# The first eight gate blocks of a gated-branch layer as two chunks of seven half-size products

**Profiler page.** How to read it: one execution, slowest core, us unless ns; L and a number is a source line. 1 busy time by engine, 2 the same in 40 slices (tenths; PEclk the granted TensorE clock), 3 DMA queues, 4 the chain that set the end, 5 groups by cost and what they waited for, 6 DMA issues and landing times.

```text
span 851.0 us, 10213 instructions
## 1 busy us (share of the span) xinstructions
PE 817.7 (96%) x3981; PEld 452.9 (53%) x3981; DVE 406.2 (48%) x879; ACT 193.0 (23%) x400; POOL 115.4 (14%) x102
## 2 busy tenths in 40 slices
PE   7999999999999999999999999999999979899994
PEld 6445466655674544555555555688544544344441
DVE  3229655566254532656657667652322682322221
ACT  4212256300010103232322323000012221111120
POOL 1000000000027620010110110111200002122212
PEclk9999999999999999999999999999999998999998
DMA  8972020200043304336225361502161559999944
GB/s 288 365 256 100 0 99 0 101 25 2 2 141 132 123 1 149 123 99 201 72 101 172 100 222 51 198 1 99 76 270 75 198 229 415 394 384 383 347 127 59
DMA packets 56120, 131.49 MB, mean 155 GB/s; under 512 B 8599, under 2 KB 17512, under 8 KB 51970
## 3 DMA queue, kind: packets, MB, share of 16 engines
q1 hardware_dynamic: 51890, 120.53, 39.1%
q0 software_dynamic: 3600, 8.15, 4.2%
q10 hardware_dynamic: 576, 2.10, 0.6%
HBM read 124.18 MB, written 10.49 MB: 158 GB/s over the span
## 4 chain that ended last, share of the span: by engine, by line
PE 91%; DVE 3%; DMA 2%; SPq 2%; issue 1%; ACT 1%; POOL 0%; POOLq 0%; DVEq 0%
PE ps L639 86%; PE ps L642 5%; DMA arena<-in_w_in 1%; DMA out<-arena,half_of 1%; SPq L516 1%; ACT arena L1397 1%; DVE arena L2297 0%; SPq L519 0%; DVE arena L2169 0%; DVE arena L2278 0%; DVE arena L1729 0%; SPq L511 0%; POOL out L2496 0%; DVE arena L2280 0%; SPq L515 0%
## 5 line engine op out<-in xcount | busy, mean ns | idle before, releaser
L639 PE MATMUL ps<-arena 128*128 128x512 f32 (+9 forms) x3162 | 730.0, 432 | 11.9 <-ACT arena L1397 3.1
L639 PEld LDWEIGHTS ps<-arena 128*128 128x128 f32 (+4 forms) x3162 | 362.3, 164 | 334.6 <-issue 310.9
L1397 ACT ACTIVATE arena<-ps 128x512 f32<-128x512 f32 (+5 forms) x132 | 55.5, 446 | 240.3 <-PE ps L639 150.3
L2470 POOL TENSOR_TENSOR arena<-arena 128x512 f32<-128x512 f32 x24 | 31.7, 1321 | 273.1 <-DVE arena L1850 216.1
L2434 POOL TENSOR_TENSOR stat<-stat,mhalf 128x1 f32<-128x1 f32 (+2 forms) x20 | 23.2, 1160 | 313.2 <-DVE stat L1647 252.6
L642 PEld LDWEIGHTS ps<-tab,arena 128*128 128x128 f32 x428 | 48.9, 143 | 30.6 <-issue 26.1
L642 PE MATMUL ps<-tab,arena 128*128 128x128 f32 x428 | 58.3, 276 | 2.9 <-PE ps L639 0.9
L1486 ACT ACTIVATE arena<-ps 128x512 f32<-128x512 f32 x24 | 14.3, 597 | 131.6 <-PE ps L639 131.6
L1818 DVE SCALAR_TENSOR_TENSOR arena<-arena,cond 128x512 f32<-128x512 f32 x56 | 42.6, 760 | 2.3 <-PE ps L642 0.6
L1850 DVE SCALAR_TENSOR_TENSOR arena<-arena,ps 128x512 f32<-128x512 f32 x24 | 16.5, 687 | 52.4 <-ACT arena L1486 52.1
L1988 DVE TENSOR_REDUCE stat<-ps 128x1 f32<-128x768 f32 (+2 forms) x32 | 27.4, 855 | 24.8 <-PE ps L639 24.3
(11 more groups left out here) (204 smaller groups left out, 451.7 us busy)
## 6 DMA issues: line engine op xcount, KB each, us to landing
arena<-in_moe_w SPq DMA_DIRECT2D x32, 1024.0 KB, 17.0
arena<-in_mod_w SPq DMA_DIRECT2D x24, 1024.0 KB, 5.3
arena<-in_w_in SPq DMA_DIRECT2D x12, 2048.0 KB, 9.5
arena<-in_moe_w SPq DMA_DIRECT2D x32, 512.0 KB, 15.5
arena<-in_w_out SPq DMA_DIRECT2D x2, 2048.0 KB, 8.3
arena<-in_x SPq DMA_DIRECT2D x4, 512.0 KB, 5.7
arena<-in_w_in SPq DMA_DIRECT2D x4, 512.0 KB, 10.9
arena<-in_w_branch SPq DMA_DIRECT2D x4, 512.0 KB, 9.5
```

Source lines behind the costliest of these rows:

```text
L639: return nc.tensor.matmul(o, l, r, start=start, stop=stop, skip_group_check=True)
L1397: return A_(o, i, ACT.Copy)
L2470: G.tensor_tensor(merged[:, ft, :], merged[:, ft, :], x, ALU.add).then_inc(merged_add, 1)
```

**Starting point.**

| | before |
|---|---|
| device time, median of 3 (lowest to highest) | 851.23 us (850.18 to 852.03) |
| the profiled execution's own time / its span | 852.83 us / 851.0 us |
| granted TensorE clock, mean | 0.989 of full speed |
| TensorE busy | 817.7 us, 96% of the span |
| VectorE busy | 406.2 us, 48% |
| ScalarE busy | 193.0 us, 23% |
| GpSimd busy | 115.4 us, 14% |
| chain that ended last, by engine | TensorE 91%, VectorE 3%, DMA 2% |

**Reference program.**

```python
aq, ak, av, fu, cq, ck, cv, gq, gfw, gbw, gi, gg, gate = jnp.split(h @ w_in, IN_SPLITS, axis=-1)

def merge_branches(branches, gate, w_branch, w_out):
    gates = jnp.split(jax.nn.sigmoid(gate), N_BRANCH, axis=-1)
    merged = gates[0] * (branches[0] @ w_branch[0])
    for b in range(1, N_BRANCH):
        merged = merged + gates[b] * (branches[b] @ w_branch[b])
    return merged @ w_out
```

**Change tried.** The first eight blocks take the path of the last eight: two chunks of four blocks, each seven half-size products (P1, P2, P6, P7, P5, P3, P4, of eight 128x256 matmuls each) with the four branch projections (b0 to b3) between them. VectorE now forms S and T sums and takes the products ahead of, between and behind the normalisation of queries and keys, whose helper is split into `squares` (which asks GpSimd for the root) and `normed` (which waits for it). The stages of the Fourier mix stand at other places between the products. On ScalarE a tanh over a pair of blocks replaces a tanh per block. Some scratch regions move. The old chunks 0 and 1 become 2 and 3, with the same order of work. The bodies of `gated_of`, `take_product` and the weight sums move up in the file.

```diff
 PLAIN_GATES = 24
-CHUNKS = 2
+EARLY = 2
+CHUNKS = 4
+FIRST_GATE = [0, 4, PLAIN_GATES, PLAIN_GATES + 4]
 FILLS = [("P", 1), ("P", 2), ("P", 6), ("P", 7), ("P", 5), ("P", 3), ("b", 0), ("b", 1), ("P", 4), ("b", 2), ("b", 3)]
 PARTS = [(i, sub) for i, (kind, _) in enumerate(FILLS) for sub in range(4 if kind == "P" else 2)]
-SUMS = ["S1", "S2", "T1", "T2", "S3", "T3", "T4", "S4"]
+SUMS = ([("T1", 0), ("T2", 0), ("S1", 0), ("S2", 0), ("T3", 0), ("S3", 0), ("T4", 0), ("S4", 0)]
+        + [(x, 1) for x in ("S1", "S2", "S3", "S4")]
+        + [(x, 2) for x in ("S1", "S2", "T1", "T2", "S3", "T3", "T4", "S4")]
+        + [(x, 3) for x in ("S1", "S2", "S3", "S4")])
+FILL_BANKS = [[6, 7, 0, 1, 6, 7, 0, 1, 6, 7, 0], [1, 6, 7, 0, 1, 6, 0, 1, 7, 6, 5],
+              [6, 7, 0, 1, 6, 7, 0, 1, 6, 7, 0], [1, 6, 7, 0, 1, 6, 7, 0, 1, 6, 7]]
...
-            pe.wait_ge(pj_done, len(groups))
-            gate_rows(0, 0, 4)
+            gate_parts(0, 0, 4)
             pe.wait_ge(yG_ready, XT)
             for j in range(2):
                 turn_y(j, 2 + 2 * j)
+            gate_parts(0, 4, 20)
             pe.wait_ge(yT_ready, 2)
-            gate_rows(0, 4, KD)
-            for g in range(1, 4):
-                gate(g)
-
             pe.wait_ge(fold_ready, 1)
             for s in range(2):
                 for ft in range(2):
@@ -966,6 +989,7 @@
                     for ft in range(2):
                         last = mm(ps[0:1, 3, ft * P:(ft + 1) * P], fuT[:, ft, HALF:HALF + 1], tab[:, DFT:DFT + P], True, True)
                 last.then_inc(fgc_done, 1)
+            gate_parts(0, 20, 32)
             pe.wait_ge(gcs_ready, 2)
             pe.wait_ge(dft_in, 48)
             for ft in range(2):
@@ -975,8 +999,8 @@
                 for s in range(2):
                     last = mm(ps[:, 3 + 2 * ft, 0:HALF + 1], gcs[:, s, ft * 256 + P:(ft + 1) * 256], dftL[:, 1, s, :], s == 0, s == 1)
                 last.then_inc(yF_done, 1)
-            for g in range(4, 7):
-                gate(g)
+            gate_parts(0, 32, 36)
+            gate_parts(1, 0, 28)
...
             pe.wait_ge(qkT_ready, 7)
-            pe.wait_ge(th_ready, 7)
-            pe.wait_ge(gm_ready, 7)
+            pe.wait_ge(gm_ready, 6)
             scores(0)
-            gate(7)
+            gate_parts(1, 28, 36)
...
             for j in range(2):
                 take_y(j, 2 + 2 * j)
-            for g in range(4):
-                tanh(g)
+            def tanh_pair(c, pair):
+
+                act.wait_ge(product_read, products_read(c, (3, 4)[pair]))
+                x = pair_th[pair].rearrange("p j n -> p (j n)")
+                A_(x, x, ACT.Tanh, scale=0.5).then_inc(th_ready, 1)
+
+            tanh_pair(0, 0)
             for s in range(2):
                 act.wait_ge(fgc_done, s + 1)
                 if s == 0:
                     copy(gcM[0:1].rearrange("p a n -> p (a n)"), ps[0:1, 3, 0:2 * P])
                 copy(gcs[:, s, :], ps[:, 2 + 2 * s, :]).then_inc(gcs_ready, 1)
+            tanh_pair(0, 1)
             for ft in range(2):
                 act.wait_ge(yF_done, ft + 1)
                 copy(eL[:, ft, :], ps[:, 2 + 2 * ft, 0:HALF + 1]).then_inc(eL_ready, 1)
-            for g in range(4, 7):
-                tanh(g)
+            tanh_pair(1, 0)
...
+            def gated_of(c, j):
+
+                dve.wait_ge(th_ready, pair_done(c, j // 2))
+                dve.wait_ge(gate_mm, fills_done(c, "b", j))
+                x = pair_th[j // 2][:, j % 2, :]
+                V.scalar_tensor_tensor(merged[:, 4 * c + j, :] if c < EARLY else x, x, 1.0, ps[:, fill_bank(c, FILLS.index(("b", j))), :], ALU.add, ALU.mult).then_inc(gm_ready, 1)
+
+            def take_product(c, p):
+
+                dve.wait_ge(gate_mm, fills_done(c, "P", p))
+                if c or p != 1:
+                    dve.wait_ge(product_read, products_read(c, p) - 1)
+                x = ps[:, fill_bank(c, FILLS.index(("P", p))), :]
+                ta = ta_of[c]
+                x2, ta2, tb2 = (y.rearrange("p (j n) -> p j n", j=2) for y in (x, ta, tb))
+                first, second = pair_th
+                if p == 1:
+                    last = V.tensor_copy(ta, x)
+                elif p == 2:
+                    if c == 1:
+                        dve.wait_ge(gm_ready, 2)
+                    if c == 3:
+                        dve.wait_ge(merged_add, PLAIN_GATES - 8 + 2)
+                    last = V.tensor_tensor(first[:, :, 0:HW], ta2, x2, ALU.add)
+                elif p == 6:
+                    last = V.tensor_tensor(ta, ta, x, ALU.add)
+                elif p == 7:
+                    last = V.tensor_tensor(tb, ta, x, ALU.add)
+                elif p == 5:
+                    if c == 1:
+                        dve.wait_ge(gm_ready, 4)
+                    if c >= EARLY:
+                        dve.wait_ge(merged_add, FIRST_GATE[c] - 8)
+                    V.tensor_tensor(second[:, :, HW:CW], tb2, x2, ALU.add)
+                    last = V.tensor_tensor(ta, ta, x, ALU.add)
+                elif p == 3:
+                    last = V.tensor_tensor(first[:, :, HW:CW], ta2, x2, ALU.add)
+                else:
+                    last = V.tensor_tensor(second[:, :, 0:HW], tb2, x2, ALU.subtract)
+                last.then_inc(product_read, 1)
+
+            low, high = slice(0, HW), slice(HW, CW)
+            B11, B12, B21, B22 = (hT[:, k, n] for k in (slice(0, HK), slice(HK, KD)) for n in (low, high))
+
+            def weight_parts(c):
+
+                w = ring[:, gates[FIRST_GATE[c]][3] % RING]
+                return [w[:, k, m] for m in (low, high) for k in (slice(0, HK), slice(HK, KD))]
+
+            def first_weight_sums(c):
+
+                n = gates[FIRST_GATE[c]][3]
+                A11, _, A21, A22 = weight_parts(c)
+                S1, S2 = Ssum[c]
+                dve.wait_ge(ring_in[n % RING], ring_value(n))
+                if c == 1:
+                    dve.wait_ge(gate_mm, fills_done(0, "P", 5))
+                    dve.wait_ge(sum_ready, sums_ready(0, "S4"))
+                V.tensor_tensor(S1, A21, A22, ALU.add).then_inc(sum_ready, 1)
+                dve.wait_ge(sum_ready, sums_ready(c, "S1"))
+                V.tensor_tensor(S2, S1, A11, ALU.subtract).then_inc(sum_ready, 1)
+
+            def third_weight_sum(c):
+
+                A11, _, A21, _ = weight_parts(c)
+                V.tensor_tensor(A21, A11, A21, ALU.subtract).then_inc(sum_ready, 1)
+
+            def fourth_weight_sum(c):
+
+                A12 = weight_parts(c)[1]
+                dve.wait_ge(gate_mm, fills_done(c, "P", 2))
+                dve.wait_ge(sum_ready, sums_ready(c, "S4") - 1)
+                V.tensor_tensor(A12, A12, Ssum[c][1], ALU.subtract).then_inc(sum_ready, 1)
+
+            def token_sum(c, i):
+
+                T = Tsum[c]
+                if i == 1:
+                    last = V.tensor_tensor(T[1], B12, B11, ALU.subtract)
+                elif i == 2:
+                    dve.wait_ge(sum_ready, sums_ready(c, "T1"))
+                    last = V.tensor_tensor(T[2], B22, T[1], ALU.subtract)
+                elif i == 3:
+                    last = V.tensor_tensor(T[3], B22, B12, ALU.subtract)
+                else:
+                    dve.wait_ge(sum_ready, sums_ready(c, "T2"))
+                    last = V.tensor_tensor(T[4], T[2], B21, ALU.subtract)
+                last.then_inc(sum_ready, 1)
...
+                if t < 2:
+                    token_sum(0, t + 1)
+                if t == 2:
+                    first_weight_sums(0)
...
-            for t in range(7):
-                if t < NT:
-                    dve.wait_ge(pj_done, min(27 + t, len(groups)))
-                    X = qk[:, t]
-                    sq = nsq.rearrange("p (h e) -> p h e", e=HD)
-                    link(V.tensor_tensor(sq, X, X, ALU.mult))
-                    link(V.tensor_reduce(stat[:, 40:52], sq, AX.X, ALU.add))
-                    rsqrt(stat[:, 40:52], stat[:, 40:52], 1.0 / HD)
-                    link(V.tensor_tensor(X, X, stat[:, 40:52].unsqueeze(2).broadcast_to([P, 12, HD]), ALU.mult))
-                    V.tensor_tensor(X, X, gain12[:, :, :], ALU.mult).then_inc(qk_norm, 1)
-                gated(t)
-                if t == 3:
-                    for ft in range(2):
-                        unfold(ft)
+            def squares(t):
+
+                dve.wait_ge(pj_done, min(27 + t, len(groups)))
+                sq = nsq.rearrange("p (h e) -> p h e", e=HD)
+                link(V.tensor_tensor(sq, qk[:, t], qk[:, t], ALU.mult))
+                link(V.tensor_reduce(stat[:, 40:52], sq, AX.X, ALU.add))
+                ask_root(stat[:, 40:52], stat[:, 40:52], 1.0 / HD)
+
+            def normed(t):
+
+                X = qk[:, t]
+                dve.wait_ge(root_done, roots[0])
+                link(V.tensor_tensor(X, X, stat[:, 40:52].unsqueeze(2).broadcast_to([P, 12, HD]), ALU.mult))
+                V.tensor_tensor(X, X, gain12[:, :, :], ALU.mult).then_inc(qk_norm, 1)
+
```

(235 more changed lines are left out.)

28 lines of the change are left out of this document (9 added, 19 removed).

**Predicted.** TensorE was taken to bound the kernel between 254 and 320 us. From 851.2, less 6.6 for products and 1.4 for waits, plus 2.0 for late copies, it predicted 845.2 us, between 842.3 and 849.5.

**After the run.** About level: a run takes 0.18% less time than it did.

The changed kernel takes 849.39 us (median of 20, 847.33 to 852.08) against 851.25 us (849.44 to 852.14): a ratio of 0.9982, 95% interval 0.9974 to 0.9989. It is faster by about 1.9 us in the medians, where 6 were forecast. The time fell inside the range of 842.3 to 849.5 us by 0.1 us; the size of the gain did not come.

The account below looks back on a forecast made before the run.

Parts of the forecast that it names:

- The saving on TensorE: TensorE, 254 to 320 us: 6.6 us less for smaller products and up to 1.4 us for waits covered.
- products of fewer columns: First two gate chunks: 32 products of 512 columns become 56 of 256, 27.7 to 24.4 us each, 6.6 us in all.
- two short waits: TensorE's waits of 0.74 and 0.69 us now lie behind products it can run: up to 1.4 us gained.
- The cost of the order: VectorE's fixed order, with `normed(2)` ahead of the fifth product and the tanh, makes copies 1 to 3 us late; 2 us subtracted.
- one stop, at the copies: Behind the fourth product TensorE wants ScalarE's copy of the Fourier result, which comes 1 to 3 us late.
- VectorE and GpSimd also slow each other: Sums beside rotary work slow each other, as a 2.17 us sum beside GpSimd shows, making the copy later; no separate size.
- strongest counter-case: Every sum at 2.17 us, normalisations wait for stretched rotaries, TensorE stalls over 10 us: about 854 us; slower given 0.09.
- busy share of VectorE: VectorE, busy under half of the stretch, gets some 26 us more; the work fits, but its order is fixed.

**Why the prediction was right in kind and wrong in size.**

**The main cause.** The change saves about 8 us of TensorE's time, and most of it goes back into two waits of 2.83 and 2.58 us that the new order of work on VectorE makes. With the same instructions on VectorE in another order, in which the late reads of products and the first two gate multiplies stand ahead of the normalisation that each had stood behind (the reordered kernel), the kernel took 844.96 us where the kernel before took 851.73 (ratio 0.9923, 0.9908 to 0.9937), against a ratio of 0.9982 (0.9974 to 0.9989) for the change as it is.

**The saving on TensorE was right.** The prediction took off 6.6 us for products of fewer columns, and 1.4 us for two short waits that would be covered. In the profile after, four half-size products took 13.98 us, 3.5 each, and both short waits were gone. In the reordered kernel the stretch from the first gate product to the first transposes of attention probabilities took 79.8 us (248.82 to 328.61) against 86.9 before (249.07 to 335.97), 7.1 less with one wait of 1.12 us left in it: 8.2 without that wait, for 8.0 forecast. The first and last line of that stretch, before and then in the reordered kernel:

```profile
249.07 3.70 PE L639 MATMUL ps<-arena 128*128 128x512 f32 x8 [0.47 <-ACT arena L1397]
...
335.97 1.50 PE L642 MATMUL ps<-tab,arena 128*128 128x128 f32 x12 [0.15 <-PE ps L639]
```

```profile
248.82 3.69 PE L666 MATMUL ps<-arena 128*128 128x256 f32 x16 [0.57 <-ACT arena L1420]
...
328.61 1.50 PE L669 MATMUL ps<-tab,arena 128*128 128x128 f32 x12 [0.15 <-PE ps L666]
```

**The cost of the order was the term that was mis-sized.** The prediction named the mechanism: the normalisation of the third query and key tile, which waits for GpSimd's root, stands ahead of the read of the fifth product and of the tanh, and the copies of the Fourier result stand behind the tanh. It put 2 us on it; the trace shows 5.4. It looked for one stop, at the copies, and there are two: the fourth product already waits for the bank of the fifth (2.83 us), and the copies come late once more (2.58 us). But the copies alone set where TensorE goes on. Without the first wait the second would have been about 5.4 us long (an estimate, the sum of the two), so it is the lateness of the copies that was put too low. The trace has 9.5 us from the start of this normalisation, right behind its root, to the end of the copies (276.25 to 285.76 us): 1.9 for the two multiplies of the normalisation, 1.2 for the read of the fifth product, 3.5 for the squares of the next tile, 0.7 for the read of the third product, 2.3 for the tanh and the copies. The squares of the next tile, which stand between the two reads, are not among the steps that the prediction names.

VectorE and GpSimd also slow each other, as the prediction feared. Where a sum or square with two inputs and a rotary operation ran at the same time, one of the two or both took longer: up to 2.05 us for a rotary operation where 0.99 is usual, 1.42 for a sum where 1.22 is usual, and 1.72 us for the first of those squares, which took 0.95 in the kernel with one read moved:

```profile
257.90 2.05 POOL L2544 TENSOR_TENSOR arena<-arena,rope 128x384 f32<-128x384 f32 x1
...
259.62 1.42 DVE L1934 TENSOR_TENSOR arena<-arena 128x1024 f32<-128x1024 f32 x1
260.03 1.86 POOL L2545 TENSOR_TENSOR arena<-arena 128x384 f32<-128x384 f32 x1
...
279.31 1.72 DVE L1991 TENSOR_TENSOR arena<-arena 128x768 f32<-128x768 f32 x1
...
280.17 1.72 POOL L2543 TENSOR_TENSOR arena<-arena,rope 128x384 f32<-128x384 f32 x1
```

The square at 279.31 us and the rotary operation beside it (280.17) took 1.72 us each; in the kernel with one read moved the square took 0.95 us beside a rotary operation that took 1.65. How much of the 5.4 us this makes is not shown: the third tile's root was ready at 276.2 us, and at 276.6 in the kernel before.

**A step was missing: the clock.** The prediction put nothing on TensorE's clock. After the two waits the granted clock stood at 0.50 until about 292 us. With the waits as long as before but filled with products of no use, it stayed at 1.00, and the second half of the Fourier stage with two branch projections took 8.82 us in place of 11.87: 3.05 us in that execution. The execution that was profiled was the slowest of 20, at 852.08 us; in the median the filled kernel gained only 0.7 us on the changed one (ratios 0.9974 and 0.9982, whose intervals overlap), so what the clock costs in a usual execution is not settled.

**The sum, corrected.** 851.25 - 8.0 for products and short waits + 5.4 for the two new waits is about 848.7, where 849.39 was measured. The 0.7 us that are left are as much as the filled kernel gained, but that gain is not clear of the noise, so this part of the sum stays open. In the profiled execution the stretch from the first gate product to the first transposes came to 87.4 us (248.94 to 336.33), 0.5 longer than before: -8.0 + 5.4 + 3.05 is 0.45. That the time still lies inside the range, by 0.1 us, is luck: the sum with the 3.05 us of the profiled execution would give about 851.7.

**What the strongest counter-case said.** It was a stall of over 10 us through GpSimd and a time of 854 us. It did not happen, but a stall through GpSimd, of 5.4 us, is what took most of the gain.

**A wait of this kind moves before it goes.** With one read moved ahead of the normalisation the wait at the fourth product vanished and the next grew to 3.69 us (ratio to before 0.9994, 0.9985 to 1.0003). With two moved, both vanished and one of 5.71 us appeared at the last branch projection (ratio 0.9999, 0.9990 to 1.0008). Only with the read of the fourth product, the first two gate multiplies and two reads of the second chunk moved ahead as well did the time fall. The busy share of VectorE told nothing here (55.2 of the 87 us from 249 to 336 us after the change): the work fitted, and its order did not.

**What to carry to other kernels.**

When an engine in a fixed order both frees TensorE's buffers and waits for a slow helper, place each read that frees a buffer ahead of the wait, and follow every such wait of the new order through to the last one, since mending the first only moves it. Write out the start of each step of the helper's own chain under contention (2.05 us for 0.99 here) before trusting a busy share. And price a wait of TensorE twice: its own length, and the lower clock that may follow it (0.50 behind the waits of 2.83 and 2.58 us here).

**What the runs showed of the hardware that was not expected.**

Two waits of 2.83 and 2.58 us with 3.69 us of products between them ended with TensorE at a granted clock of 0.50 until about 292 us. The clock also fell after the single wait of 3.69 us of the kernel with one read moved, to 0.50 from 285 to 294 us. There the second half of the Fourier stage and two branch projections took 13.70 us, against 8.82 at 1.00 in the filled kernel. The cost was 3.05 us behind waits of 5.4 us in all, and 4.88 us behind the one wait of 3.69.

Stretches at 0.50 also differ from profile to profile in a part that the change does not touch, the experts: whole slices of 2 us at 0.50 lie between 700 and 706 us and between 728 and 730 us in the kernel before, and between 700 and 702 us alone with two reads moved. There TensorE stood idle for 4 to 5 of the 45 us from 690 to 735, and the mean granted clock was 0.89 in the profiles of the kernel before, the changed and the reordered one, 0.92 with one read moved and with the waits filled, and 0.96 with two reads moved. In the kernel before alone, the 14 executions with a mean clock of 0.989 took 851.53 to 852.81 us and the three with 0.993 took 849.87 to 850.17. This scatter is as large as the gain of the change, so two single executions cannot be compared by their total time here.
